# Two chunks of an expert weight block in one split operation

## What was changed

A block's four chunks are split by two operations of 128 x 2048 on ScalarE and two on VectorE. The waits are those of the second chunk of each pair, and the semaphores are raised by two at the end of an operation. The loads, the matrix products and their waits stay.

```diff
             def split_hi_moe(block):
                 q, place, turn = block
-                for c in range(NC_CH):
+                for c in (0, 2):
                     act.wait_ge(*landed(place, turn, c))
+                    act.wait_ge(*landed(place, turn, c + 1))
                     if not (isinstance(q, int) and q < 3):
-                        act.wait_ge(moe_used, used(q - 3) + c + 1)
-                    act.copy(expert_hi(place, c), landing(place, c)).then_inc(hi_done, 1)
+                        act.wait_ge(moe_used, used(q - 3) + c + 2)
+                    two = slice(c, c + 2)
+                    act.copy(expert_hi(place, two), landing(place, two)).then_inc(hi_done, 2)
...
             def split_lo_moe(block):
                 q, place, _ = block
-                for c in range(NC_CH):
-                    dve.wait_ge(hi_done, NC_CH * (NB + q) + c + 1)
-                    dve.tensor_tensor(expert_lo(place, c), landing(place, c), expert_hi(place, c).bitcast(F32),
-                                      ALU.subtract).then_inc(lo_done, 1)
+                for c in (0, 2):
+                    two = slice(c, c + 2)
+                    dve.wait_ge(hi_done, NC_CH * (NB + q) + c + 2)
+                    dve.tensor_tensor(expert_lo(place, two), landing(place, two), expert_hi(place, two).bitcast(F32),
+                                      ALU.subtract).then_inc(lo_done, 2)
```

## The program it belongs to

```python
out = jnp.zeros_like(t)
for e in range(N_EXPERTS):
    gg, uu = jnp.split(t @ w_gate_up[e], 2, axis=-1)      # 1024 -> 512 and 512
    out = out + combine[:, e:e + 1] * ((jax.nn.silu(gg) * uu) @ w_down[e])   # 512 -> 1024
```

## Where the time went without the edit

| | |
|---|---|
| median of 3 executions | 1522.71 us (1520.79 to 1524.54) |
| the profiled execution, its own time | 1521.02 us |
| its span in the trace | 1519.2 us |
| mean granted clock of TensorE | 0.934 |
| busy over the span: TensorE, VectorE, ScalarE | 85%, 65%, 43% |
| busy in the 40 us from 1360 to 1400: TensorE, VectorE, ScalarE | 39.40, 36.80, 31.39 us |
| DMA in these 40 us | 376 GB/s, share of the engines 1.03 |
| median us from issue to landing, 512 KB loads of the gate, up and down place | 7.1, 5.3, 6.5 |
| one split of 128 x 1024, mean: ScalarE, VectorE | 1.05, 1.22 us |

### One profiled run, no edit

The page is one execution under the profiler, slowest core; times in us unless marked ns, Lnnn a source line. Parts: engine busy times, 40 slices in busy tenths (PEclk is TensorE's granted clock), DMA queues, the critical chain, the costliest instruction groups (busy, mean ns, idle before and its releaser), DMA issues.

```text
span 1519.2 us, 20818 instructions
## 1 busy us (share of the span) xinstructions
PE 1294.9 (85%) x6816; PEld 1055.9 (70%) x6816; DVE 984.9 (65%) x1800; ACT 649.1 (43%) x962; POOL 187.9 (12%) x247
## 2 busy tenths in 40 slices
PE   6899999999999877889895899994089999999940
PEld 3577777677887766788885688774078877777730
DVE  3655521839552777655555753697569989999946
ACT  2423222223222566554543221101257877777722
POOL 0011111011122000000000100100402212112201
PEclk9799999999999999999997899996589999999975
DMA  9856554543536766521102543546549999999834
GB/s 350 263 181 215 189 206 159 170 170 104 174 135 193 176 171 156 148 74 50 36 19 93 165 151 108 176 153 245 203 171 354 360 366 381 389 384 377 302 146 69
DMA packets 144803, 301.20 MB, mean 198 GB/s; under 512 B 19324, under 2 KB 24988, under 8 KB 144728
## 3 DMA queue, kind: packets, MB, share of 16 engines
q1 hardware_dynamic: 122104, 232.19, 44.8%
q0 software_dynamic: 21184, 62.79, 13.0%
q10 hardware_dynamic: 1440, 5.24, 1.1%
HBM read 258.76 MB, written 53.99 MB: 206 GB/s over the span
## 4 chain that ended last, share of the span: by engine, by line
PE 64%; DVE 13%; issue 7%; DMA 7%; ACT 4%; POOL 2%; SPq 1%; POOLq 0%; ACTq 0%; DVEq 0%
PE psum_pair L1537 7%; PE psum_pair L1539 7%; PE psum_pair L1538 7%; DMA expert_in<-h_rows,rows_wanted 5%; PE psum_pair L1637 4%; PE psum_pair L1676 4%; PE psum_pair L1624 4%; PE psum_pair L1677 4%; PE psum_pair L1678 4%; PE psum_pair L1614 3%; PE psum_pair L1766 2%; PE psum_pair L1768 2%; PE psum_pair L1767 2%; PE psum_pair L1751 2%; PE psum_pair L1752 2%
## 5 line engine op out<-in xcount | busy, mean ns | idle before, releaser
L1537 PE MATMUL psum_pair<-w_parts,h_hi 128*128 128x512 f32 x520 | 209.5, 403 | 6.3 <-DVE h_lo L1160 6.3
L1539 PE MATMUL psum_pair<-w_parts,h_lo 128*128 128x512 f32 x520 | 205.1, 394 | 0.0
L1538 PE MATMUL psum_pair<-w_parts,h_hi 128*128 128x512 f32 x520 | 205.0, 394 | 0.0
L1182 DVE TENSOR_REDUCE minus_max<-psum_pair 128x1 f32<-128x640 f32 (+1 forms) x160 | 114.2, 715 | 98.0 <-PE psum_pair L1614 97.4
L870 ACT ACTIVATE p_unnormed<-psum_pair,minus_max 128x640 f32<-128x640 f32 (+1 forms) x160 | 113.4, 709 | 143.6 <-DVE minus_max L1182 143.5
L1018 DVE TENSOR_TENSOR w_parts<-w_raw,w_parts 128x1024 fp32r<-128x1024 f32 x72 | 83.3, 1219 | 106.1 <-ACT w_parts L785 106.0
L1614 PE MATMUL psum_pair<-k_bundle,q_bundle 128*128 128x512 f32 (+1 forms) x576 | 127.4, 340 | 6.3 <-ACT p_unnormed L870 5.6
L1637 PE MATMUL psum_pair<-v_bundle,p_turned 128*128 128x64 f32 (+1 forms) x1008 | 131.4, 275 | 0.0
L1537 PEld LDWEIGHTS psum_pair<-w_parts,h_hi 128*128 128x128 f32 x520 | 99.0, 190 | 37.3 <-issue 18.3
L1637 PEld LDWEIGHTS psum_pair<-v_bundle,p_turned 128*128 128x128 f32 x1008 | 122.9, 193 | 1.3
L1539 PEld LDWEIGHTS psum_pair<-w_parts,h_lo 128*128 128x128 f32 x520 | 99.0, 190 | 21.3
(11 more groups left out here) (304 smaller groups left out, 2584.1 us busy)
## 6 DMA issues: line engine op xcount, KB each, us to landing
w_raw<-in_w_gate_up SPq DMA_DIRECT2D x76, 512.0 KB, 5.3
w_raw_c<-in_w_gate_up SPq DMA_DIRECT2D x72, 512.0 KB, 7.1
w_raw_b<-in_w_down SPq DMA_DIRECT2D x72, 512.0 KB, 6.5
w_raw<-in_w_in SPq DMA_DIRECT2D x52, 512.0 KB, 8.6
ada_raw<-in_w_ada SPq DMA_DIRECT2D x32, 512.0 KB, 6.9
k_bundle<-k_transposed SPq DMA_DIRECT2D x28, 384.0 KB, 8.7
q_transposed<-turned_staging POOLq DMA_DIRECT2D x20, 512.0 KB, 4.5
ada_raw_early<-in_w_ada SPq DMA_DIRECT2D x16, 512.0 KB, 8.7
```

What stands on the lines that cost most here:

```text
L1182: dve.tensor_reduce(nmax[:, m % RR:m % RR + 1], spair(m)[:, 0:width(j)], AX.X, ALU.max, negate=True).then_inc(nb_done, 1)
L1537: pe.matmul(bank(n), a_hi, hi, start=first, stop=False)
L1538: pe.matmul(bank(n), a_hi, lo, start=False, stop=False)
L1539: last = pe.matmul(bank(n), a_lo, hi, start=False, stop=end)
```

## Measured

Run time went up by 0.72%.

The kernel with the change takes 1534.11 us (median of 5 executions, 1530.77 to 1535.27) against 1522.71 us before: the ratio is 1.0072, with a 95% interval of 1.0060 to 1.0084. That is 11.4 us slower. The profiled execution of the kernel after took 1532.74 us, and its span is 1530.9 us, 11.7 us longer than that of before.

What follows compares the result with a forecast made beforehand. TensorE was taken to set the pace in the expert stage, waiting only 10.1 us for gathered rows; taking back 2 us gave 1522.7 - 2 = 1520.7 us, range 1513 to 1527, bound 1512.6.

Steps and rivals of the forecast that it cites:

- fewer and longer operations save nothing by themselves: ScalarE's and VectorE's splits: fewer starts only shorten sums of 3.88 and 4.62 us, off the path, so no gain.
- the added latency of the low parts is covered by slack: Expert blocks: low parts end at most 6.56 us after ScalarE's start, at 1207.8; TensorE first reads them at 1213.02.
- later reloads leave the gather less to share the DMA engines with: Down block's reloads beside the gather come up to 1.2 us later; 2 of TensorE's 10.1 us wait taken back.
- the gather's 7.30 us: Gather of a later tile's rows, sharing the DMA engines with the loads; its end ends TensorE's wait.
- two loads issued at once could double the wait: Paired reloads hold the gather up longer; TensorE's 10.1 us wait doubles, giving 1532.8 us; chance of slower 0.16.

## Afterwards

### Why the prediction was wrong

**The main cause.** The change made the kernel 11.4 us slower (ratio 1.0072, 1.0060 to 1.0084) because GpSimd's gather of the rows for a later tile gets going later. Each tile of the loop uses three weight blocks (gate, up and down), and the gather is issued while VectorE makes the low parts (raw minus high) of a down block. The gather instruction starts its own work only when the VectorE operation running at that moment has ended, and the change made these operations 2.29 us long instead of 1.22. It took 2.74 us instead of 1.21 (medians) in the 17 gathers of the loop. TensorE's wait for the rows rose from 10.1 to 20.6 us, and the loop of 16 tiles from 295.6 to 305.7 us. With single low parts put back in the down blocks alone, those split beside the gather, the gather instruction took 1.61 us and the kernel 1524.27 us, a ratio of 1.0013 (1.0000 to 1.0025) to the kernel before. With the low parts of a down block in one operation of 128 x 4096, which starts only after the gather, the instruction took 1.03 us and the kernel 1524.51 us, a ratio of 1.0012 (0.9999 to 1.0024). With pairs of low parts in the down blocks as the only edit to the kernel before, it took 2.83 us and the kernel 1528.22 us, a ratio of 1.0042 (1.0029 to 1.0056).

**The other part of the loss** comes, as far as the runs show it, from the paired low parts of the up block while the gather is late. In the change the up block's raw chunks are reloaded in pairs, up to 0.95 us past the start of the store of finished rows that GpSimd issues ahead of the gather, and the gather lands 8.4 us after its start. Where pairs are made in the down blocks alone, it lands after 7.8 us. Putting single low parts back in the up blocks of the changed kernel brought 8.0 us and a ratio of 1.0045 (1.0028 to 1.0062). Holding all the up block's reloads back to the end of its split, with down pairs only, brought 9.2 us and 1553.91 us (ratio 1.0195). Whether the two parts simply add up stays open: with pairs in the gate and up blocks and single low parts in the down blocks, the ratio was 1.0013, and within the intervals this and the 1.0042 of the down pairs could give the whole loss. That the transfer shares the DMA engines with loads still under way is the likeliest reading; which packets it waits behind was not measured.

**That fewer and longer operations save nothing by themselves** was right. VectorE's busy time fell by 7.7 us and ScalarE's by 10.1 us over the whole span, and neither was waited for.

**That the added latency of the low parts is covered by slack** was right. TensorE did not wait for weights between 1130 and 1440 us after the change, and pairs of high parts with single low parts, which also make VectorE wait for two high parts, took 1519.00 us against 1522.99.

**That later reloads leave the gather less to share the DMA engines with, for a gain of 2 us,** is the step that failed. It counted the gather's 7.30 us as transfer. Its first 1.2 us are GpSimd's own instruction, and 0.30 us of those were already a wait for VectorE to finish (1217.57 to 1217.87). The term that was left out is this wait: 1.84 us with the change (1217.39 to 1219.23). The shorter copy ahead of it gave back 0.67 us. The transfer itself did not get longer: from the end of the instruction to the landing it took about 5.7 us instead of 5.8. Over 16 tiles this small difference of medians is near the gain that was forecast, but no run confirms it, and the wait was many times larger. Nor are later reloads a gain as such: those of the up block came nearer to the gather.

**That two loads issued at once could double the wait, for 1532.8 us,** was named as the way to a slower time. The price fitted: the wait doubled and the time was 1534.1. That is luck, since as the main cause the mechanism was wrong: with the reloads paired and the splits left single, the kernel took 1521.15 us against 1522.99.

**The small rest.** Besides the loop's 10.1 us, the profiled execution after lost 1.7 us behind the loop, where TensorE ran for 3.2 us at the lower of its two levels (granted clock 0.50, which is 1.2 GHz), shortly after a pause of 2.15 us; before, the same pause was followed by the upper level alone. This came by windows of us, PE busy, PEld busy, DVE, ACT, POOL, granted clock, DMA share and GB/s, after:

```profile
1466.40:1469.60 3.20, 3.20 (x9) 2.52 (x8) 0.00 (x0) 0.00 (x0) 0.19 (x1) 0.50 0.06 16
1470.00:1472.50 2.50, 2.50 (x12) 2.05 (x11) 0.00 (x0) 0.00 (x0) 0.00 (x0) 1.00 0.00 0
```

and before:

```profile
1456.00:1461.00 5.00, 5.00 (x24) 4.02 (x22) 0.00 (x0) 0.00 (x0) 0.23 (x2) 1.00 0.04 10
```

No run tied this stretch to the change.

### What to carry to other kernels

An instruction has a cost for whoever shares something with it, besides its own time: ahead of making VectorE's operations longer, look at what GpSimd issues beside them, and whether that ends a wait of the engine that sets the pace. The sign was there before the change: the gather instruction took 1.21 us in the loop and 0.99 to 1.06 us in the three gathers ahead of it, where no split of VectorE ran beside it:

```profile
L1947 POOL DMA_INDIRECT expert_in<-h_rows,words_of_slot x3: 988/1027/1059, 1097.6 to 1120.0; - x3
```

And the place of an operation matters more than its length: one of 128 x 4096 that starts after the gather left it at 1.03 us. When loads are regrouped, look at when they are issued relative to the one transfer that TensorE waits for.

### What the runs showed of the hardware

- VectorE's subtraction of two operands in SBUF, the on-chip memory, holds up a GpSimd instruction to its end. A copy of 128 x 1 words takes 0.20 us free and 0.87 us beside operations of 1.22 us; the gather takes 1.03 us free, 1.21 or 1.61 us beside operations of 1.22 us (by where their ends fall), and 2.74 or 2.83 us beside operations of 2.29 us. The Trainium skill, "SBUF — State Buffer", section "Who interferes with whom", states that a VectorE instruction with two SBUF inputs contends with a GpSimd instruction that reads SBUF, and that the ports the two engines share are an exclusive lock. The traces agree: the copy ended 0.05 us after the VectorE operation, and the gather, whose list of rows lies in SBUF, 0.9 us after it.
- In the same section of "SBUF — State Buffer" the Trainium skill tells of a probe in which `tensor_tensor`, the operation that makes the low parts here, did not stall a DMA. For the indirect gather here the measurement decides: it was held up by 1.84 us with the change.
- VectorE's operations do not get visibly longer by it: before the change, the four of an up block took 4.62 us while GpSimd did nothing (from 1209.43), and the four of the down block behind it 4.63 us with the copy and the gather beside them.
- The time from a gather's start to its landing changes with when loads ahead of it are issued: 7.8 us where the four loads of 512 KB of an up block came from 4.0 us before the store ahead of the gather, and 9.2 us where they were held back until 0.6 us before it.
